# Attention quotients computed on VectorE instead of GpSimd, with the engines' orders planned again

**Profiler page.** One profiled execution on the slowest core, in us unless ns is written; L12 is line 12 of the kernel. 1 busy time (PEld: TensorE's weight loads), 2 busy tenths in 40 slices (PEclk: granted clock), 3 DMA queues, 4 the chain that ended last, 5 costly groups with the idle time before them and its releaser, 6 DMA issues.

```text
span 2085.9 us, 25410 instructions; the slowest of 8 cores (2060.4 to 2085.9 us)
## 1 busy us (share of the span) xinstructions
PE 1611.4 (77%) x7766; PEld 723.2 (35%) x7766; DVE 1035.6 (50%) x1876; ACT 906.7 (43%) x1305; POOL 493.8 (24%) x634
## 2 busy tenths in 40 slices
PE   0043668687659899979999976767788899999995
PEld 0043223233323334434444432323332334444442
DVE  2533646376743346575453556456653355332334
ACT  0100327687667834030202135877787923112023
POOL 2243431066541110022222104046541000000000
PEclk9999988899989999989999989989999999999997
DMA  9755164334454260342225255121131052222302
GB/s 187 164 98 101 38 133 76 91 63 85 92 100 88 67 131 11 56 94 52 66 57 98 84 164 78 52 65 46 60 91 52 1 121 40 42 41 48 60 15 121
DMA packets 90724, 163.14 MB, mean 78 GB/s; under 512 B 35952, under 2 KB 55024, under 8 KB 84320
## 3 DMA queue, kind: packets, MB, share of 16 engines
q0 software_dynamic: 37232, 76.11, 22.7%
q1 hardware_dynamic: 53360, 85.40, 12.5%
HBM read 195.55 MB, written 42.01 MB: 114 GB/s over the span
## 4 chain that ended last, share of the span: by engine, by line
PE 54%; DVE 14%; DMA 10%; issue 7%; ACT 7%; SPq 5%; POOL 2%; DVEq 0%; ACTq 0%; POOLq 0%
PE pp L1824 15%; PE pp L1800 14%; PE pp L1395 5%; PE pp L1416 4%; DVE Qr L747 3%; PE pp L1778 3%; PE pp L1154 3%; DMA Xr<-tab_dr 3%; SPq L1726 2%; DMA prm_dr<-Qr 2%; PE pp L1504 2%; DMA ndgv<-Kr 1%; PE pp L927 1%; DVE Hr L637 1%; DMA h_sb<-h 1%
## 5 line engine op out<-in xcount | busy, mean ns | idle before, releaser
L1429 ACT ACTIVATE Xr<-pp 128x1024 bf16<-128x1024 f32 x416 | 413.9, 1024 | 131.3 <-PE pp L1395 127.5
L1800 PE MATMUL pp<-Hr,Vr 128*128 128x512 bf16 x1536 | 342.6, 383 | 5.4 <-DVE Xr L1833 5.4
L1824 PE MATMUL pp<-Kr,Vr 128*128 128x512 bf16 x1536 | 339.7, 383 | 0.0
L1416 PE MATMUL pp<-Xr,Vr 128*128 128x512 bf16 (+1 forms) x896 | 264.4, 377 | 44.5 <-DVE Xr L1538 44.4
L1395 PE MATMUL pp<-Qr,Kr 128*128 128x512 bf16 (+1 forms) x896 | 260.6, 379 | 43.8 <-ACT Xr L1429 29.1
L1810 ACT ACTIVATE Vr<-pp 128x512 bf16<-128x512 f32 x192 | 113.5, 598 | 358.8 <-PE pp L1800 350.8
L1833 DVE SCALAR_TENSOR_TENSOR Xr<-pp,mod_sb,Xr 128x512 f32<-128x512 f32 x192 | 142.4, 750 | 155.2 <-PE pp L1824 154.0
L1800 PEld LDWEIGHTS pp<-Hr,Vr 128*128 128x128 bf16 x1536 | 151.3, 99 | 189.3 <-issue 14.0
L1824 PEld LDWEIGHTS pp<-Kr,Vr 128*128 128x128 bf16 x1536 | 151.2, 99 | 183.5 <-issue 6.3
L1816 DVE TENSOR_TENSOR Kr<-Vr 128x512 bf16<-128x512 bf16 x192 | 81.9, 440 | 197.6 <-ACT Vr L1810 197.0
L1154 PE MATMUL pp<-Hr,Xr 128*128 128x512 bf16 x480 | 128.5, 420 | 28.9 <-DVE Vr L1117 15.1
(11 more groups left out here) (196 smaller groups left out, 2052.3 us busy)
## 6 DMA issues: line engine op xcount, KB each, us to landing
Vr<-w POOLq DMA_DIRECT2D x32, 1024.0 KB, 10.6
Vr<-wada POOLq DMA_DIRECT2D x12, 1024.0 KB, 22.6
Xr<-xT SPq DMA_DIRECT2D x6, 2048.0 KB, 25.8
Ur<-wada POOLq DMA_DIRECT2D x48, 256.0 KB, 4.5
Xr<-prm_dr SPq DMA_DIRECT2D x16, 512.0 KB, 3.7
Xr<-tab_dr SPq DMA_DIRECT2D x16, 384.0 KB, 4.5
xpark<-Xr SPq DMA_DIRECT2D x3, 2048.0 KB, 6.3
Xr<-xpark SPq DMA_DIRECT2D x3, 2048.0 KB, 10.1
```

The lines of the kernel that those rows point to most:

```text
L1416: ins = pe.matmul(bank(obank(u, e))[:, qc], lhsT=V4[:, vt, h["v"], 64 * e:64 * e + 128], rhs=pT[i % 3][:, at:at + n], start=(k == 0 and j ...
L1429: act.activation(out=pT[i % 3], in_=PP[i % 2][:, :], func=AF.Exp, scale=UNITS[u][1]["sc"]).then_inc(*a_ex.mark((l, i)))
L1800: ins = pe.matmul(bank(b), lhsT=W1V[n % 4][:, c, m0:m0 + 128], rhs=Ht[:, c, g * 512:(g + 1) * 512], start=(c == 0), stop=(c == 7))
L1824: ins = pe.matmul(bank(b), lhsT=W2V[2 + j // 4][:, j % 4, f * 128:(f + 1) * 128], rhs=aT[:, j, g * 512:(g + 1) * 512], start=(j == 0), sto ...
```

**Old kernel.**

| what | value |
|---|---|
| time, median of 3 runs | 2090.46 us (2088.1 to 2097.85) |
| profiled execution, its own time | 2086.96 us |
| its span, slowest core (core 3) | 2085.9 us |
| TensorE matmul busy | 1611.4 us (77%) |
| VectorE busy | 1035.6 us (50%) |
| ScalarE busy | 906.7 us (43%) |
| GpSimd busy | 493.8 us (24%) |
| chain of work that ended last | TensorE 54%, VectorE 14%, DMA 10%, issue 7%, ScalarE 7%, GpSimd 2% |
| attention stage of layer 0 / layer 1 | about 401 to 741 us / 1358 to 1669 us of the span |

**Reference program.**

```python
def attend(q, k, v, scale):
    ...
    def block(qblk):
        s = jnp.einsum('bqhgd,bkhd->bhgqk', qblk, kf)
        p = jax.nn.softmax(s, axis=-1)
        return jnp.einsum('bhgqk,bkhd->bqhgd', p, vf)
...
    o1 = attend(q[..., 0, :], k[..., 0, :], v, scale)
    o2 = attend(q[..., 1, :], k[..., 1, :], v, scale)
    o = rmsnorm(o1 - lam * o2, p['diff_subln_g']) * (1.0 - lam_init)
...
    o_diff = diff_attention(dq, dk, dv, p, lam_init)
    o_gqa = attend(gq, gk, gv, GQA_HEAD_DIM ** -0.5).reshape(b, t, -1)
    o_ssm, hT_re, hT_im = ssm_mixer(u, h0_re, h0_im, p)
    o_mla = attend(mq, mk, mv, (MLA_NOPE + MLA_ROPE) ** -0.5).reshape(b, t, -1)
    mixed = jnp.concatenate([o_diff, o_gqa, o_ssm, o_mla], axis=-1).astype(h.dtype)
    return mixed @ p['w_out'], ...
```

**Modification.** The multiplication `un` of every unit (24 for each layer, 128 partitions by 512 float32 elements) is issued by VectorE and no longer by GpSimd, with the same operands, output and waits. Its counter is now one of VectorE, and all that waited on the old counter waits on the new one. In the plan it gets VectorE as its engine and 0.72 us in place of 1.45 us, so `attention_orders` gives new orders for all four engines.

```diff
         end = [("rae", u)]
         if dst[0] == "m":
-            put(("un", u), "pool", 1.45, end, 1)
+            put(("un", u), "dve", 0.72, end, 1)
             continue
         first, same, before = pair_of(u)
         if dst[2] == 0:
-            put(("un", u), "pool", 1.45, end + ([("dout", same)] if same is not None else []), 1)
+            put(("un", u), "dve", 0.72, end + ([("dout", same)] if same is not None else []), 1)
             continue
-        put(("un", u), "pool", 1.45, end + [("un", first)], 1)
+        put(("un", u), "dve", 0.72, end + [("un", first)], 1)
         put(("dif", u), "dve", 0.75, [("un", u)], 2)
...
             u = op[1]
             i = 0 if op[0] == "ce" else 1
-            for w in sDVE.new((pe_pv_c, (l, LAST[u])), *([(g_un, (l, u - 2))] if u >= 2 else []),
+            for w in sDVE.new((pe_pv_c, (l, LAST[u])), *([(v_qu, (l, u - 2))] if u >= 2 else []),
...
+        elif op[0] == "un":
+            u = op[1]
+            g, _, dst = UNITS[u]
+            same = pair_of(u)[1] if dst[0] == "d" and dst[2] == 0 else None
+            for w in sDVE.new((a_ax, (l, "rae", u)),
+                               *([(v_un, (l, "dout", same))] if same is not None else [])):
+                dve.wait_ge(*w)
+            dve.tensor_tensor(out=unit_out(u), in0=Ob[u % 2], in1=Db[u % 2], op=MUL).then_inc(*v_qu.mark((l, u)))
         elif op[0] == "dif":
             u = op[1]
-            for w in sDVE.new((g_un, (l, u)), (g_un, (l, pair_of(u)[0]))):
+            for w in sDVE.new((v_qu, (l, u)), (v_qu, (l, pair_of(u)[0]))):
...
     def pool_aux(l, op):
-        if op[0] == "un":
-            u = op[1]
-            g, _, dst = UNITS[u]
-            same = pair_of(u)[1] if dst[0] == "d" and dst[2] == 0 else None
-            for w in sPOOL.new((a_ax, (l, "rae", u)),
-                               *([(v_un, (l, "dout", same))] if same is not None else [])):
-                pool.wait_ge(*w)
-            pool.tensor_tensor(out=unit_out(u), in0=Ob[u % 2], in1=Db[u % 2], op=MUL).then_inc(*g_un.mark((l, u)))
-        elif op[0] == "W":
+        if op[0] == "W":
...
```

More of the change, by code:

```diff
@@ L565, in _emit @@
         C("v_" + n) for n in ("set", "ada", "t", "h", "in", "un", "ax", "op", "w1", "w2", "sb")]
-    g_set, g_vone, g_un, g_ax, g_sb = [C("g_" + n) for n in ("set", "vone", "un", "ax", "sb")]
+    g_set, g_vone, g_ax, g_sb = [C("g_" + n) for n in ("set", "vone", "ax", "sb")]
+    v_qu = C("v_qu")
     d_x = [C(f"d_x{i}", 16) for i in range(3)]
@@ L1748, in sp_attention @@
             else:
-                for w in sSP.new((pe_pv_c, (l, len(STEPS) - 1)), (g_un, (l, len(UNITS) - 2)), (g_un, (l, len(UNITS) - 1)),
+                for w in sSP.new((pe_pv_c, (l, len(STEPS) - 1)), (v_qu, (l, len(UNITS) - 2)), (v_qu, (l, len(UNITS) - 1)),
                                  *[(v_un, (l, "dout", u)) for u in DIFF_ENDS]):
@@ L1768, in pe_oproj @@
     def pe_oproj(l, g):
-        for w in sPE.new(*[(g_un, (l, u)) for u, x in enumerate(UNITS) if x[0] == g and x[2][0] == "m"],
+        for w in sPE.new(*[(v_qu, (l, u)) for u, x in enumerate(UNITS) if x[0] == g and x[2][0] == "m"],
                          *[(v_un, (l, "dout", u)) for u in DIFF_ENDS if UNITS[u][0] == g], (v_ax, (l, "zout", 0, g)),
```

**Predicted.** No engine was taken as full during the SSM rounds; afterwards ScalarE's exponentials set the pace. About 4 us gained per layer, perhaps 3 let through, made 6 us for two layers: 2084 us, range 2060 to 2110.

**Effect.** New time over old: 1.0109, so slower.

The changed kernel took 2116.5 us (median of 7 runs) beside 2090.46 us (7 runs) of the kernel before. The ratio is 1.0109, with a 95% interval of 1.0084 to 1.0135, so about 23 us were lost. The two medians count every run, while the ratio leaves out the few in which a whole die ran at a lower clock.

A forecast was written before the change was run, and what follows sets the result against it.

The forecast's parts named there:

- 24 quotients take 16.5 to 26 us of VectorE: Each layer's attention stage: 24 multiplications at 0.69 us, or slower 1.09 us, go onto VectorE; GpSimd loses 24 x 1.27 = 30 us.
- VectorE is the more wanted of the two engines: SSM rounds: GpSimd waits 66.7 us for VectorE's T, TensorE 27.8 us for VectorE's copies out of PSUM.
- the trade in the rounds: About 14 units per layer: 14 x (0.6 x 1.27 - 0.7 x 0.69) = 4 us gained, perhaps 3 let through; two layers 6.
- the orders of all engines change too: Both attention stages: new engine orders can move either stage by some microseconds in either direction.
- after the rounds ScalarE hides both: After the SSM rounds: ScalarE's exponentials, 46.9 of 50 us busy, hide GpSimd's saving and VectorE's added work.
- The way to a slower end: SSM rounds: VectorE waits at quotients for ScalarE's reciprocals, holding up copies or T; about 2118 us, chance of slower 0.28.
- The price of 2.7 us for each wait in the rounds: From GpSimd's 31.9 us for 12 quotients; half of 28 such waits in the rounds were taken to cost 2 us.

**Why the prediction was wrong.**

The forecast was 2084 us with a range of 2060 to 2110, a small gain or nothing; measured were 2116.5 us, 1.1% more (1.0084 to 1.0135).

The main cause. The change did two things, it moved the quotients to VectorE and it gave all engines new orders, and only the second cost time. With the quotients on VectorE and everything else in the old order the kernel took 2090.75 us (ratio 0.9987, 0.9967 to 1.0006). With the quotients left on GpSimd and everything else in the new order it took 2113.65 us (1.0107, 1.0076 to 1.0137). The new orders lose by bringing TensorE, which keeps its order, to a product whose data are still being loaded, so that the scores and value products behind it stand too. Kernels in which these loads were moved show it for most of the loss:

- In layer 0, where the stage grew by 10.3 us, the idle time of TensorE ahead of the product `S` of SSM rounds 3 to 8 grew from 15.7 to 24.5 us. In the kernel before, in the place shown in its trace, a round's tables landed 10.7 us after the round that frees their buffer had ended, while the plan allows 6.0. With these loads issued ahead of that round's last steps and stores, in both kernels, the idle time is under 1 us and layer 0's stage is 314.9 us with the new orders and 321.9 with the old ones: the loss of 10.3 us turned into a gain of 7.0.
- In layer 1, where the stage grew by 12.1 us, the last SSM round ended 9.2 us later in its stage (core 3). By then the weights of the output projection were being loaded, and the load of the GLU's input, which took 4.6 us before, took 12.3 us beside them. TensorE stood 13.2 us for it in place of 1.6. With only the weight loads put behind that load, it took 4.6 us, the stage 314.4 in place of 321.7 us, and the kernel 2103.05 in place of 2116.5 us (ratios to the kernel before 1.0056 and 1.0109). 200 us into this stage, on core 3, the changed kernel was not yet behind, with 132 of 208 exponentials to 130; most of the loss came in this one stall. The other 4.8 of the 12.1 us were not traced to one cause.

Point by point:

- That 24 quotients take 16.5 to 26 us of VectorE, at 0.69 to 1.09 us each, and give GpSimd 30 us back, was right: 35.1 us for 48, 0.68 to 0.86 us each, and GpSimd's busy time fell by 57 us in all.
- That VectorE is the more wanted of the two engines was read from GpSimd's wait of 66.7 us for `T` "in the rounds". That reading was wrong: 51.6 us of it are one wait, the longest in its row, which ended with the first round's `T`, 13 us into the stage. Only 15.1 us belong to the rounds after it.
- That the trade in the rounds is worth about 4 us a layer, 6 us in all, is not refuted, but too small to see: the move alone measured between 0.33% faster and 0.06% slower, which holds a gain of 6 us (0.3%). With the tables loaded early in both kernels, the change made the kernel some 4 us faster, in four runs of each.
- That the orders of all engines change too, "which can move either stage by some microseconds in either direction", is the step that failed. It was taken as noise around zero and sized at a few microseconds, although it is the larger part of the change. It moved the two stages by 10.3 and 12.1 us, both the same way. What could have shown the risk was in the trace of before: TensorE already waited 17.9 and 10.7 us for the rounds' tables, and 13.6 us in layer 0 for the GLU's input, so the plan's 6 and 8 us could be seen to be too short there. That an order planned with them would wait longer still, and by how much, those rows did not show.
- That after the rounds ScalarE hides both is true of the engines' work, but not of a load that lands late: in layer 1 ScalarE, out of scores, stood 14.8 us in one piece when TensorE stood at the GLU's product.
- The way to a slower end, about 2118 us if VectorE stands at quotients waiting for their reciprocals while a copy or `T` is behind them, came close in its time by luck; the mechanism was not the one. VectorE stood 30.0 us ahead of quotients in both layers, but with the quotients on VectorE in the old order it stood 19.8 us (core 3) and nothing was lost; TensorE's waits for VectorE's copies fell from 27.8 to 22.1 us in layer 1. The price of 2.7 us for each wait in the rounds was too high as well. It came from 31.9 us for 12 quotients of both layers, and only 1.1 us of that, for six of them, fell before the end of the rounds. For layer 1 up to there, in the kernel before, the same row reads:

```profile
L1629 POOL TENSOR_TENSOR Hr<-Xr 128x512 bf16<-128x512 f32 x3 | 3.8, 1269 | 1.0 <-ACT Xr L1438 1.0
```

What stays open: why the new orders space layer 1's rounds so unevenly was not tried by itself. On core 3 the last two rounds ended 12.9 and 25.0 us after the one before them, where it was 20.5 and 16.0 us, although GpSimd had less to do, and with the tables loaded early the new orders still give 10.8 and 24.3 us. With the tables loaded early the last round of layer 1 ends only 3.8 us later than with the old orders (171.8 to 168.0), where it was 11.6 us later, so the loads had a large part in that, although TensorE's own wait for the tables was only 2.0 us longer there.

The waits do not add up exactly to the growth of the stages either. In layer 0 (means of six cores) TensorE's wait for the adaLN weights grew too, from 4.2 to 8.8 us, and its idle time ahead of scores and value products fell by 5.5 us; in layer 1 the latter fell by 1.6 us. TensorE's granted clock was lower as well, on core 3 0.89 in place of 0.92 of full speed over layer 0's stage and 0.92 in place of 0.94 over layer 1's; what share of the loss that is was not separated. The runs, not the sum, carry the conclusion.

**What to carry to other kernels.**

Where an instruction order is planned from assumed durations, a change of one duration is a change of the whole order, so run the two apart: the work moved with the old order kept, and the new order with the work left in place. Check the plan's durations of loads against the trace first, since an engine that keeps its order can stand for as long as a load is later than planned, and everything behind it stands too. The largest gain found here was none of the change: issuing the next tables as soon as their buffer was free, not behind the round's last steps and eight stores, took 1.2% off the kernel before.

**What the runs showed of the hardware.**

Loads of different queues that were in flight together landed much later. The GLU's input comes in two loads of 384 KB, and the second took 4.6 us with no weight load in flight and 12.3 us beside eight weight loads of 256 KB each; the last of the eight stores ahead of it took 4.4 us to land in place of 1.5. A load of 2 MB followed it in both kernels. With only the weight loads put behind it, it took 4.6 us again. In the profile SyncE's loads are counted on a hardware queue (q1), the weight loads that GpSimd issues on a software queue (q0).

The Trainium skill, "DMA: Bandwidth & Descriptors", section "Queues, rings and completion order", says that each DMA engine takes turns, packet by packet, between the queues that have work for it. The trace agrees as far as it goes: the load was issued at 198.1 us of the stage, behind all eight weight loads, and landed at 210.4 us, ahead of the last two of them, which land from 197.5 to 218.2.
